# Two key blocks per Exp in the causal attention loop of a hybrid decoder layer

### What does this kernel compute?

```python
def moba_attention(q, k, v):          # 8 heads: own 256-key block, and top-3 past blocks
    gate = jnp.einsum('bhtd,bhnd->bhtn', q, k_mean)
    _, sel_idx = lax.top_k(gate, n_sel)
    ...
    s_own = jnp.where(k_pos[None, :] <= q_pos[:, None], s_own, NEG_INF)
    p = jax.nn.softmax(jnp.concatenate([s_sel, s_own], axis=-1), axis=-1)
    out = p_sel @ v_sel + p_own @ v_own

def forgetting_attention(q, k, v, log_f):   # 8 heads
    cum = jnp.cumsum(log_f, axis=-1)
    s = q @ k.T * scale + cum[..., :, None] - cum[..., None, :]
    s = jnp.where(k_pos[None, :] <= q_pos[:, None], s, NEG_INF)
    return jax.nn.softmax(s, axis=-1) @ v

def hybrid_layer(...):
    mod = (jax.nn.silu(c) @ w_ada + b_ada)             # adaLN: shift, scale, gate
    hn = rms_norm(x, g_mix) * (1.0 + sc1) + sh1
    proj = hn @ w_in                                   # 1024 -> 3080
    ...
    x = x + gt1 * (o @ w_out)
    hn = rms_norm(x, g_ffn) * (1.0 + sc2) + sh2
    u = conv3(hn @ w_up) + conv_b                      # 1024 -> 2 x 2816
    a, val = jnp.split(u, 2, axis=-1)
    x = x + gt2 * ((jax.nn.silu(a) * val) @ w_down)
```

### What was edited?

Steps that lie wholly below the diagonal are taken two at a time: two S matmuls fill two neighbouring banks, one Exp of 1024 columns reads both, and two AV matmuls follow. The four steps on a chunk's diagonal stay single. A head has 28 units instead of 40 steps. The score buffers are two pairs of banks instead of three banks, and S runs one unit ahead instead of two. Since four banks hold scores, the transposed sums and the broadcast reciprocals, which had banks 6 and 7, share bank 7; the broadcast is done in two halves of 256 columns, each with its own multiplication on VectorE. The distances of the deferred work are changed and now count units.

```diff
-    pt = [sb(B3.take(1024), 512, BF16) for _ in range(3)]
-    dlo_b3 = sb(B3.take(1024), 512, BF16)
+    pt2 = [sb(B3.take(2048), 1024, BF16) for _ in range(2)]
+    dlo_b3 = sb(junk_o, 512, BF16)
...
-    s_banks = (0, 1, 2)
-    o_banks = (3, 4)
-    tr_banks = (5,)
-    LOOK = 2
-    PRE = 24
+    s_banks = (0, 1, 2, 3)
+    o_banks = (4, 5)
+    tr_banks = (6,)
+    LOOK = 1
+    PRE = 22
...
-    steps = []
+    units3 = []
     for hg in range(16):
         for c in range(4):
-            for j in range(4 * c + 4):
-                steps.append((hg, c, j))
-    NS_ = len(steps)
+            for j in range(0, 4 * c, 2):
+                units3.append((hg, c, "pair", j))
+            for j in range(4 * c, 4 * c + 4):
+                units3.append((hg, c, "single", j))
+    NS_ = len(units3)
     first_step = {}
-    for si, (hg, c, j) in enumerate(steps):
+    for ui, (hg, c, kind, j) in enumerate(units3):
         if hg not in first_step:
-            first_step[hg] = si
+            first_step[hg] = ui
...
     ncnt = [0]
-
-    def do_S(si):
-        hg, c, j = steps[si]
+    LOOK = 1
+
+    def do_S(ui):
+        hg, c, kind, j = units3[ui]
         cf = head_cfg(hg)
         W = cf["W"]
-        q0 = max(512 * c, 128 * j)
-        N = 512 * (c + 1) - q0
-        sbk = pbank(s_banks[si % 3])
-        diag = j >= 4 * c
-        mm(sbk[:, 0:N], cf["ktb"][0:W, j * 128:(j + 1) * 128], cf["qtb"][0:W, q0:q0 + N], True, not diag)
-        if diag:
+        b0 = 2 * (ui % 2)
+        if kind == "pair":
+            q0 = 512 * c
+            for t_ in range(2):
+                mm(pbank(b0 + t_), cf["ktb"][0:W, (j + t_) * 128:(j + t_ + 1) * 128], cf["qtb"][0:W, q0:q0 + 512], True, True)
+            st_info[ui] = (q0, 512, b0)
+        else:
+            q0 = 128 * j
+            N = 512 * (c + 1) - q0
+            sbk = pbank(b0)
+            mm(sbk[:, 0:N], cf["ktb"][0:W, j * 128:(j + 1) * 128], cf["qtb"][0:W, q0:q0 + N], True, False)
             mm(sbk[:, 0:128], ident_b, tribias_b, False, True)
-        st_info[si] = (q0, N, sbk)
-
-    def do_rest(si):
+            st_info[ui] = (q0, N, b0)
+
+    def do_rest(ui):
         nonlocal ocnt
-        hg, c, j = steps[si]
+        hg, c, kind, j = units3[ui]
         cf = head_cfg(hg)
-        q0, N, sbk = st_info[si]
+        q0, N, b0 = st_info[ui]
         if j == 0:
             obank_of[(hg, c)] = pbank(o_banks[ocnt % 2])
             ocnt += 1
         ob = obank_of[(hg, c)]
-        ptb = pt[si % 3]
+        ptb = pt2[ui % 2]
+        Mv = cf["Mv"]
+        if kind == "pair":
+            act(ptb, psum[:, b0 * 512:b0 * 512 + 1024], AF.Exp, bias=zero_ap, scale=1.0)
+            for t_ in range(2):
+                mm(ob[0:Mv, :], cf["va"][:, j + t_, 0:Mv], ptb[:, t_ * 512:(t_ + 1) * 512], (j + t_) == 0, False)
+            return
+        sbk = pbank(b0)
         act(ptb[:, 0:N], sbk[:, 0:N], AF.Exp, bias=zero_ap, scale=1.0)
         last = (j == 4 * c + 3)
-        mm(ob[0:cf["Mv"], q0 - 512 * c:512], cf["va"][:, j, 0:cf["Mv"]], ptb[:, 0:N], j == 0, last)
+        mm(ob[0:Mv, q0 - 512 * c:512], cf["va"][:, j, 0:Mv], ptb[:, 0:N], j == 0, last)
         if last:
             nb = ncnt[0] % NNB
             ncnt[0] += 1
             srp, rows, pair = cf["srp"], cf["rows"], cf["pair"]
             copy("dve", srow[nb][srp:srp + 1, :], ob[srp:srp + 1, :])
             copy("dve", osb[nb][rows, :], ob[rows, :])
+            pcol = pbank(7)[:, 256:260]
+            bch = pbank(7)[:, 0:256]
 
             def mk_pcol(j4, nb=nb, srp=srp):
                 def f():
-                    pcol = pbank(6)[:, 0:4]
                     tr(pcol[:, j4:j4 + 1], srow[nb][srp:srp + 1, j4 * 128:(j4 + 1) * 128], ones_f[srp:srp + 1, 0:1])
                     if j4 == 3:
                         P.op("dve", (lambda o, a: (lambda e: e.reciprocal(out=o, in_=a)))(rcol[nb], pcol),
@@ -894,18 +911,18 @@
                            rlo[nb].unsqueeze(2).to_broadcast([128, 4, 128]), ALU.mult)
                 return f
 
-            def fin_hi(nb=nb):
-                mm(pbank(7), ones_b, dhi[nb], True, False)
-
-            def fin_lo(nb=nb, rows=rows, pair=pair, c=c):
-                bcb = pbank(7)
-                mm(bcb, ones_b, dlo[nb], False, True)
-                tt("dve", oT[rows, pair, c * 512:(c + 1) * 512], osb[nb][rows, :], bcb[rows, :], ALU.mult)
-            base = si + LOOK
+            def mk_fin(hf, nb=nb, rows=rows, pair=pair, c=c):
+                def f():
+                    mm(bch, ones_b, dhi[nb][:, hf * 256:(hf + 1) * 256], True, False)
+                    mm(bch, ones_b, dlo[nb][:, hf * 256:(hf + 1) * 256], False, True)
+                    tt("dve", oT[rows, pair, c * 512 + hf * 256:c * 512 + (hf + 1) * 256],
+                       osb[nb][rows, hf * 256:(hf + 1) * 256], bch[rows, :], ALU.mult)
+                return f
+            base = ui + LOOK
             for j4 in range(4):
-                deferred.append((base + 4 + j4, mk_pcol(j4)))
-            deferred.append((base + 13, fin_hi))
-            deferred.append((base + 14, fin_lo))
+                deferred.append((base + 3 + j4, mk_pcol(j4)))
+            deferred.append((base + 11, mk_fin(0)))
+            deferred.append((base + 13, mk_fin(1)))
```

More of the change, by code:

```diff
@@ L341, in build_program @@
     rank_s = sb(CA.take(224), 56, F32)
-    junk = sb(CA.take(2048), 1024, BF16)
+    junk_o = CA.take(2048)
+    junk = sb(junk_o, 1024, BF16)
     CEND = CA.p
@@ L915, in build_program @@
         wo_i = n - first_step[9] - 4
-        if wo_i >= 0 and wo_i % 5 == 0 and wo_i // 5 < 8:
-            p_ = wo_i // 5
+        if wo_i >= 0 and wo_i % 4 == 0 and wo_i // 4 < 8:
+            p_ = wo_i // 4
             wout_v = wout_d.rearrange("p (k c) -> p k c", k=8)
```

### What does the profiler show before the change?

The page is one execution under the profiler, slowest core; times in us unless marked ns, Lnnn a source line. Parts: engine busy times, 40 slices in busy tenths (PEclk is TensorE's granted clock), DMA queues, the critical chain, the costliest instruction groups (busy, mean ns, idle before and its releaser), DMA issues.

```text
span 1481.1 us, 21197 instructions; the slowest of 8 cores (1471.8 to 1481.1 us)
## 1 busy us (share of the span) xinstructions
PE 1208.9 (82%) x6516; PEld 573.5 (39%) x6516; DVE 923.4 (62%) x1420; ACT 752.2 (51%) x1214; POOL 243.6 (16%) x224
## 2 busy tenths in 40 slices
PE   0186547899899999889999894589898998989888
PEld 0152224444444444444444342434343433434333
DVE  4508882574266666666666436567748865875885
ACT  1062211233488888768888401567416732751670
POOL 1014440024100000230000000023202320330230
PEclk9999986999999999989999897699999999999999
DMA  9852145441000001110000340022112112121105
GB/s 227 158 68 32 16 65 79 58 64 23 1 1 1 1 1 30 43 44 1 1 1 15 103 168 1 27 73 43 30 56 58 30 29 71 29 40 46 30 15 227
DMA packets 34557, 74.32 MB, mean 50 GB/s; under 512 B 2960, under 2 KB 21392, under 8 KB 34320
## 3 DMA queue, kind: packets, MB, share of 16 engines
q0 software_dynamic: 22928, 30.43, 14.3%
q1 hardware_dynamic: 11520, 42.54, 8.7%
HBM read 94.99 MB, written 8.39 MB: 70 GB/s over the span
## 4 chain that ended last, share of the span: by engine, by line
PE 47%; DVE 26%; issue 12%; ACT 6%; DMA 5%; another core or an unknown queue 2%; DVEq 1%; POOL 1%; ACTq 0%; POOLq 0%; SPq 0%
PE psum L467 40%; DVE arena L457 10%; DVE arena L439 8%; ACT arena L436 6%; PE psum L471 6%; DVE arena L461 4%; DMA arena<-w_ada 2%; DMA arena<-w_down 2%; DVE arena L634 2%; DVE arena L553 1%; DMA arena<-w_in 1%; DVE arena L448 1%; DVEq L221 1%; DVE arena L646 0%
## 5 line engine op out<-in xcount | busy, mean ns | idle before, releaser
L467 PE MATMUL psum<-arena 128*128 128x512 bf16 (+12 forms) x5428 | 1121.0, 351 | 205.0 <-DMA arena<-w_ada 70.0
L467 PEld LDWEIGHTS psum<-arena 128*128 128x128 bf16 (+5 forms) x5428 | 467.7, 102 | 730.9 <-issue 332.7
L436 ACT ACTIVATE arena<-psum,arena 128x512 bf16<-128x512 f32 x704 | 409.6, 642 | 91.9 <-PE psum L467 59.6
L436 ACT ACTIVATE arena<-arena 128x1024 f32<-128x1024 f32 (+3 forms) x319 | 193.6, 633 | 274.2 <-DVE arena L634 78.6
L457 DVE SCALAR_TENSOR_TENSOR arena<-arena 128x1024 f32<-128x1024 f32 x176 | 263.2, 1516 | 64.4 <-ACT arena L436 54.9
L439 POOL TENSOR_TENSOR arena<-arena 128x1024 bf16<-128x1024 f32 (+3 forms) x132 | 189.6, 1447 | 583.4 <-DVE arena L457 484.4
L436 ACT ACTIVATE arena<-psum 128x1024 f32<-128x1024 f32 (+2 forms) x184 | 146.4, 796 | 231.6 <-PE psum L467 224.1
L439 DVE TENSOR_TENSOR arena<-psum,arena 128x1024 f32<-128x1024 f32 (+5 forms) x173 | 148.1, 861 | 131.8 <-PE psum L467 123.1
L439 DVE TENSOR_TENSOR arena<-arena 128x4 f32<-128x4 f32 (+5 forms) x370 | 184.1, 519 | 54.9 <-DMA arena<-w_down 22.8
L461 DVE COPY arena<-psum 64x512 f32<-64x512 f32 (+4 forms) x209 | 138.5, 665 | 114.2 <-PE psum L471 80.0
L471 PE MATMUL psum<-arena 1*128 1x1 f32 (+4 forms) x1088 | 156.6, 250 | 62.6 <-DVE arena L461 25.3
(11 more groups left out here) (16 smaller groups left out, 46.9 us busy)
## 6 DMA issues: line engine op xcount, KB each, us to landing
arena<-x SPq DMA_DIRECT2D x32, 512.0 KB, 22.2
arena<-w_ada POOLq DMA_DIRECT2D x12, 1024.0 KB, 12.3
arena<-w_up POOLq DMA_DIRECT2D x22, 512.0 KB, 5.3
arena<-w_down SPq DMA_DIRECT2D x22, 512.0 KB, 3.7
out<-arena SPq DMA_DIRECT2D x16, 512.0 KB, 2.7
arena<-w_in POOLq DMA_DIRECT2D x6, 1024.0 KB, 10.4
arena<-w_out SPq DMA_DIRECT2D x8, 512.0 KB, 3.6
arena<-bcastb SPq DMA_DIRECT2D x1, 1024.0 KB, 8.6
```

The costliest lines, as they stand in the source:

```text
L436: return P.op("act", lambda e: e.activation(out=out, in_=in_, func=func, **kw), reads=rd, writes=wr)
L467: return P.op("pe", lambda e: e.matmul(out, lhsT=lhsT, rhs=rhs, start=start, stop=stop), reads=[lhsT, rhs], writes=[out])
```

### What were the times without the change?

| what | value |
|---|---|
| time, median of 2 runs | 1484.1 us |
| profiled execution | 1482.65 us, span of the slowest core 1481.1 us |
| spans of the cores | 1471.8 to 1481.1 us |
| TensorE matmul (PE) busy | 1208.9 us, 82% |
| VectorE (DVE) busy | 923.4 us, 62% |
| ScalarE (ACT) busy | 752.2 us, 51% |
| GpSimd (POOL) busy | 243.6 us, 16% |
| chain that ended last | PE 47%, DVE 26%, issue 12%, ACT 6%, DMA 5% |

### Did it help?

New time over old: 1.137, so slower.

The changed kernel takes 1692.6 us (median) against 1484.3 us: 208 us more. The ratio is 1.137, with a 95% interval of 1.1325 to 1.1423. (Some executions of either kernel are slower as a whole, with a lower granted clock on one die or both: the medians hold them, the ratio leaves them out.) Taken from the first and the last Exp of the stage on each core, attention lasts 445 us before (mean of 8 cores) and 636 us after (656 us on the slowest core). The 191 us that it grew by are nearly all of the 193 us by which the mean span grew: the stages before and after attention are unchanged, and this is one stage grown by 43%.

The account below looks back on a forecast made before the run. ScalarE was taken to bound attention, the only stage affected; per head, -2.5 (saving) + 3 (diagonal idle) + 2 (bank 7) - 1.5 (overlap) = +1 us, +6 to +16 us over 16 heads, giving 1494 us, within 1455 to 1530 us.

Parts of the forecast that it names:

- 0.3 for slower: Whole kernel: chance of 0.3 for slower by over 2%, beside 0.5 for within 2% and 0.2 for faster.
- The pace of the stage: Attention: ScalarE sets it, busy for 135.4 of 160 us; a head takes about 26.8 us.
- the saving: Exps of pairs in attention: each of 12 pairs saves about 0.25 us, 2 to 3 us per head, 32 to 48 in all.
- The two new waits: Attention: ScalarE idle on each chunk, 2.4 to 3.6 us per head, and transposes waiting in bank 7, 2 us per head.
- idle at the diagonal: Diagonal of each chunk: with S one unit ahead, 0.6 to 0.9 us of new ScalarE idle, 2.4 to 3.6 us per head.
- the ring of Exp, AV, S and next Exp: Attention: Exp n+2 waits for Exp n, AV n and S n+2; claimed nearly hidden for pairs.
- The five meetings per head in bank 7: Sums and broadcasts on the same units: the transpose waits for VectorE, some 0.4 us beyond the slack each, 2 us per head.
- the old 4 us of idle: Attention before the change: ScalarE idle 4 us per head, said to overlap partly with the new waits, counted as -1.5 us.
- The sum of +1 us per head: Attention: -2.5 + 3 + 2 - 1.5 us per head, less where the slack holds more; +6 to +16 us over 16 heads.
- The prediction's strongest way on the other side: Attention: one unit of lookahead and shared bank make every TensorE disturbance stop ScalarE, 2.5 us more per head, ending at 1525 us.

### Why was the prediction wrong?

The prediction was 1494 us, within 1455 to 1530 us, with 0.3 for slower; the kernel took 1692.6 us. All times named here are medians of the slowest core, before 1484 us.

**The main cause** is that the change removes TensorE's freedom to run ahead in two ways at once: S runs one unit ahead instead of two, and the transposed sums and the broadcasts share bank 7, which makes TensorE stand still until VectorE has read it. Put into the kernel before, with single Exps of 512 columns, the first alone gave 1643 us (one run), the second alone 1578 us, both 1704 us, a loss as large as the change's. Eased in the changed kernel as far as the banks allow (AV behind the next S alone 1635 us, broadcasts on other units alone 1648 us), both together gave 1574 us with all pairs in place: 119 of the 208 us.

**The pace of the stage was read rightly, and the saving nearly.** The prediction said that ScalarE sets the pace and that each pair saves about 0.25 us, 32 to 48 us in all. (Its head of 26.8 us is 26.9 by its own rows, 160 us for 238 Exps, 40 per head; nothing hangs on it.) ScalarE's busy time on the Exp's group went from 409.6 to 385.4 us, so 24 us were saved: the wide Exp takes 1.09 us (the prediction had 1.03, from an activation in another stage) against 1.28 us for two, and the 512-column Exps that stay take 0.69 instead of 0.64 us, a mean of Exps that partly overlap. But the saving wasn't worth anything. ScalarE stopped setting the pace, and undoing the wide Exp alone made the changed kernel 33 us faster (one run).

**The two new waits were named rightly and priced too low.** It said that S one unit ahead leaves ScalarE idle at the diagonal, 2.4 to 3.6 us per head, but that for pairs the ring of Exp, AV, S and next Exp is nearly hidden. It isn't: the two hand-overs between the engines measured 0.14 and 0.20 us in the kernel with S one step ahead, and with them a ring of two steps took 1.62 us where the Exps need 1.28. For pairs the same parts give 1.11 + 0.14 + 3 x 0.21 + 0.38 + 0.20 = 2.46 us against some 2.1 us of Exp, an estimate from these rows. The five meetings per head in bank 7 came as foreseen (60 waits of 0.67 us in 500 us, about five per head of 40 us). But the prediction charged 0.4 us each beyond the slack, and counted 1.5 us of the old 4 us of idle as overlapping with the new waits. Little slack was left to hide them: behind one such wait ScalarE idled 1.03 us, about half of it from the wait (an estimate).

**The step that failed is one that is missing from the sum: TensorE's clock.** The sum of +1 us per head (saving, idle at the diagonal, meetings in bank 7, less the overlap) has no term for it. All terms were priced at the granted clock of 1.00 that the stretch before the change showed. After the change about 54% of the stage ran at half clock (1.2 GHz) against 5% before. At half clock a matmul of 512 columns holds TensorE for 0.43 us and not 0.21, so the ring is longer and the waits remain; on the slowest core the clock stayed at half from 663 us to beyond 750 us. That low clock and waits keep each other up is a reading of this and wasn't tried by itself.

What the clock cost was estimated in two ways. The first is a straight line through 120 intervals (8 cores, 15 from one head's last Exp to the next's), their length against their share at half clock: 27.1 us per head at full clock before, 30.2 us after and 18.2 us more at half clock. By it, waiting at full clock cost 3 us per head net of the saving (50 us in all, against a forecast of 6 to 16 us), and the clock about 9 us per head (some 145 us). The second is an experiment: one useless 512-column matmul more on each single unit took the share at half clock from 54% to 23%, and the kernel from 1693 to 1653 us (one run) with 55 us of matmul work added. So the clock costs time of its own: 39 us for 31 points of the share if the added work was free, 94 us if all of it counted, which for the 49 points that the change added makes some 60 to 150 us. The split holds for this kernel alone: with one step of lookahead and the shared bank in the kernel before, the line gives 35.1 us at full clock and 11.3 us more at half clock, so there the waits are the larger part.

**How the clock fell** can be read in stretches of 4 us of the changed kernel's slowest core (columns: stretch and its length, busy us and count of TensorE, weight loads, VectorE, ScalarE and GpSimd, granted clock, DMA share, GB/s):

```profile
624.00:628.00 4.00, 3.78 (x14) 1.47 (x14) 1.47 (x3) 2.12 (x2) 0.00 (x0) 0.63 0.00 0
...
636.00:640.00 4.00, 3.32 (x14) 1.48 (x13) 2.41 (x5) 2.08 (x2) 0.00 (x0) 0.67 0.00 1
640.00:644.00 4.00, 3.33 (x25) 1.97 (x26) 1.10 (x2) 1.51 (x4) 0.00 (x0) 1.00 0.00 0
644.00:648.00 4.00, 3.04 (x24) 1.68 (x23) 3.61 (x9) 2.87 (x4) 0.00 (x0) 1.00 0.01 4
...
652.00:656.00 4.00, 3.13 (x17) 1.36 (x15) 1.51 (x5) 2.95 (x4) 0.00 (x0) 1.00 0.00 0
656.00:660.00 4.00, 2.72 (x18) 1.37 (x19) 2.49 (x6) 2.73 (x6) 1.04 (x1) 1.00 0.00 0
660.00:664.00 4.00, 3.00 (x13) 1.22 (x13) 1.71 (x3) 2.12 (x2) 0.00 (x0) 0.82 0.00 0
664.00:668.00 4.00, 4.00 (x19) 1.99 (x17) 1.81 (x5) 1.74 (x3) 0.00 (x0) 0.50 0.00 0
```

From 640 to 660 us TensorE is at full clock and busy for 68 to 83% of each stretch, where the kernel before has 92%; the longest of its waits that the timeline shows between 640 and 663 us is 0.92 us. Then the clock halves. The Trainium skill describes this in "TensorE: Matmul & The Clock Gate", section "A second HAM failure mode: psum-queue depth-cycling": TensorE idles briefly between groups of matmuls, often enough that its clock swings between its two levels. The trace agrees: the rows above show the clock fall near 625 us, rise near 639 us and fall again near 663 us.

**The prediction's strongest way on the other side** was drawn with the right mechanism, every disturbance of TensorE stopping ScalarE, but at 2.5 us per head and 1525 us; it measured 12.1 us per head.

**Open:** with both waits eased the changed kernel is still 91 us slower than before. Bank 7 is still shared in it, and TensorE still waits 26.7 + 14.5 us in 400 us for VectorE's multiplications there. The rest is of the size that the shared bank alone cost the kernel before (95 us), which makes it the first suspect; whether it is all of the rest was not tried, since the eight banks leave none for a pair kernel without sharing.

### What carries over to other kernels?

Where two engines hand work to and fro, price a change of buffering by its ring (work of both engines plus the two hand-overs, here 0.14 and 0.20 us) against the work of the pacing engine, and treat every lost step of lookahead and every newly shared PSUM bank as a wait for the slowest of its users. Where a change adds waits to TensorE, ask what its clock will do: here small waits that by an estimate cost 3 us per head at full clock came to 12 us. A saving on the pacing engine counts only as long as it keeps setting the pace.

### What did the runs show of the hardware?

- TensorE's clock fell from 2.4 to 1.2 GHz with no wait over 0.92 us in the 20 us ahead of it, and swung between both levels throughout the stage. Time and mean granted clock (of the whole span) go side by side, but not strictly: 1574, 1578, 1635, 1643, 1648, 1660, 1693 and 1704 us at 0.91, 0.91, 0.88, 0.88, 0.86, 0.88, 0.86 and 0.85.
- More matmul work made a kernel faster (one run): 39 us less for 55 us of filler, at a mean clock of 0.90 to 0.93 instead of 0.84 to 0.87.
- The two disturbances add up to less than their sum in the kernel before (161 + 95 against 222 us), and easing both gives more than the parts in the changed one (45 + 58 against 119 us).
- An Exp of 512 columns occupied ScalarE for 0.64 us on average where it mostly ran back to back and for 0.69 us when isolated; one of 1024 columns took 1.09 us.
- A matmul of 512 columns was followed by the next after 0.21 us at full clock and after 0.43 us at half clock.
